# Sums of X's squares over partitions as two rounded products for all tokens at once, and a rearranged ple stage

**Profile.** One profiled execution on the slowest core, in us unless ns is written; L12 is line 12 of the kernel. 1 busy time (PEld: TensorE's weight loads), 2 busy tenths in 40 slices (PEclk: granted clock), 3 DMA queues, 4 the chain that ended last, 5 costly groups with the idle time before them and its releaser, 6 DMA issues.

```text
span 2862.8 us, 35361 instructions
## 1 busy us (share of the span) xinstructions
PE 2832.0 (99%) x14250; PEld 2365.8 (83%) x14250; DVE 1551.5 (54%) x2281; ACT 1161.9 (41%) x1835; POOL 36.6 (1%) x38
## 2 busy tenths in 40 slices
PE   8999999999999999999999999999999999999999
PEld 7888897598888898888976788888887889888887
DVE  5443466755442575442567564433765756756437
ACT  4232253653232563232536543223654545332235
POOL 0000000000000000000000000000001100000000
PEclk9999999999999999999999999999999999999999
DMA  4333323033333223333232223333232223332331
GB/s 151 96 96 101 124 63 78 31 96 104 99 100 96 82 82 110 96 96 97 80 98 52 89 82 96 99 99 111 74 92 79 91 82 96 103 103 96 103 118 60
DMA packets 201154, 264.94 MB, mean 93 GB/s; under 512 B 34720, under 2 KB 154400, under 8 KB 200992
## 3 DMA queue, kind: packets, MB, share of 16 engines
q1 hardware_dynamic: 200848, 262.50, 30.1%
q10 hardware_dynamic: 144, 0.19, 0.0%
HBM read 258.44 MB, written 2.10 MB: 91 GB/s over the span
## 4 chain that ended last, share of the span: by engine, by line
PE 91%; DVE 5%; ACT 2%; issue 1%; DMA 1%; SPq 0%; ACTq 0%; DVEq 0%
PE banks L542 28%; PE banks L543 28%; PE banks L544 28%; PE banks L950 1%; DVE WL L441 1%; PE banks L972 1%; ACT WH L436 1%; PE banks L1009 1%; PE banks L961 1%; DVE Y L1729 1%; DVE HL L1646 0%; DVE X L1735 0%; PE banks L1013 0%; DMA raw<-in_w_o 0%; ACT HH L1195 0%
## 5 line engine op out<-in xcount | busy, mean ns | idle before, releaser
L542 PE MATMUL banks<-HH,WH 128*128 128x512 f32 (+1 forms) x3160 | 1150.8, 364 | 22.7 <-DVE HL L1646 16.1
L543 PE MATMUL banks<-HH,WL 128*128 128x512 f32 (+1 forms) x3160 | 1141.2, 361 | 0.0
L544 PE MATMUL banks<-HL,WH 128*128 128x512 f32 (+1 forms) x3160 | 1140.9, 361 | 0.0
L441 DVE TENSOR_TENSOR WL<-raw,WH 128x1024 fp32r<-128x1024 f32 (+1 forms) x482 | 581.4, 1210 | 1000.7 <-ACT WH L436 1000.0
L436 ACT ACTIVATE WH<-raw 128x1024 fp32r<-128x1024 f32 (+1 forms) x482 | 500.9, 1043 | 1022.8 <-PE banks L544 806.5
L542 PEld LDWEIGHTS banks<-HH,WH 128*128 128x128 f32 x3160 | 597.7, 189 | 125.1 <-issue 18.5
L543 PEld LDWEIGHTS banks<-HH,WL 128*128 128x128 f32 x3160 | 597.8, 189 | 90.9 <-issue 1.0
L544 PEld LDWEIGHTS banks<-HL,WH 128*128 128x128 f32 x3160 | 597.6, 189 | 90.7
L542 PE MATMUL banks<-HIDH,WH 128*128 128x512 f32 (+1 forms) x1056 | 377.7, 358 | 0.0
L544 PE MATMUL banks<-HIDL,WH 128*128 128x512 f32 (+1 forms) x1056 | 376.8, 357 | 0.0
L543 PE MATMUL banks<-HIDH,WL 128*128 128x512 f32 (+1 forms) x1056 | 376.8, 357 | 0.0
(11 more groups left out here) (256 smaller groups left out, 1945.7 us busy)
## 6 DMA issues: line engine op xcount, KB each, us to landing
raw<-in_w_up SPq DMA_DIRECT2D x264, 256.0 KB, 3.1
raw<-in_w_down SPq DMA_DIRECT2D x112, 512.0 KB, 3.5
raw<-in_w_gate SPq DMA_DIRECT2D x168, 256.0 KB, 2.8
raw<-in_w_in SPq DMA_DIRECT2D x68, 512.0 KB, 3.7
raw<-in_w_ple_gate SPq DMA_DIRECT2D x24, 512.0 KB, 3.7
raw<-in_w_out SPq DMA_DIRECT2D x16, 512.0 KB, 3.8
raw<-in_w_rg_out SPq DMA_DIRECT2D x8, 512.0 KB, 3.5
raw<-in_w_o SPq DMA_DIRECT2D x8, 512.0 KB, 3.5
```

The costliest lines, as they stand in the source:

```text
L441: e.tensor_tensor(WL[tile_of[u]][:, 0:n], raw[raw_of(u)][:, 0:n], WH[tile_of[u]][:, 0:n].bitcast(F32), ALU.subtract).then_inc(*low.done((u,)))
L542: e.matmul(o, wh, ah, start=start, stop=False, skip_group_check=skip)
L543: e.matmul(o, wl, ah, start=False, stop=False, skip_group_check=skip)
L544: return e.matmul(o, wh, al, start=False, stop=stop, skip_group_check=skip)
```

**Timings so far.**

- median of 3 runs: 2865.32 us (2865.1 to 2866.89)
- profiled execution, its own time: 2864.94 us
- its span: 2862.8 us
- TensorE matmul busy: 2832.0 us, 99%
- VectorE busy: 1551.5 us, 54%
- ScalarE busy: 1161.9 us, 41%
- chain that ended last: TensorE 91%, VectorE 5%, ScalarE 2%
- granted TensorE clock: 0.999
- TensorE waiting for HL (L1646): 16.1 us in 5 waits, the longest 11.0
- L560, ones x sums of squares: x44 records (two for each matmul), 377 ns median

**Computes.**

```python
def rmsnorm(x, g):
    return x * lax.rsqrt(jnp.mean(x * x, axis=-1, keepdims=True) + EPS) * g

def swiglu(x, w_gate, w_up, w_down):
    return (jax.nn.silu(x @ w_gate) * (x @ w_up)) @ w_down

# ffn
x = x + 0.5 * rmsnorm(swiglu(rmsnorm(x, g_pre), w_gate, w_up, w_down), g_post)
# ple, first block
h = rmsnorm(x, g_ple_pre)
e = jax.nn.sigmoid(h @ w_ple_gate) * (p @ w_ple_proj)
x = x + rmsnorm(e, g_ple_post)
# ple, second block (the last stage)
gate = jax.nn.sigmoid(rms_norm(x, g_ple_gate) @ w_ple_gate)
x = x + gate * rms_norm(p @ w_ple_proj, g_ple_post)
```

**Patch.** The sums of both halves are folded in one VectorE instruction into TZ (the two G tiles). ScalarE copies the fold to XSH in fp32r (the high part), VectorE subtracts it to get XSL (the low part), and TensorE multiplies both, 512 columns each, with ones in fp32r. There is one such pair of matmuls per stage; in ffn and mixer stages it stands in the second group, in ple stages where the two old ones stood. R is then made in one Ln and one Exp of 512 columns. In the ple stages before the last, the squares of the first four output chunks are taken and summed 512 wide, the first gate's sigmoid comes ahead of the last weight split, the sum over partitions of the first half's output squares comes one unit of weights earlier, and the output scale of the first half, the update of X and the remaining gates are put in another order on ScalarE and VectorE. In mix2 the fourth chunk's gates come ahead of one weight split.

```diff
-        TOTAL_X = [G[0], G[1]]
+        XSH = hid_tile("XSH", [P, T], 26, F32R)
+        XSL = at("XSL", [P, T], F32R, g_at + 6 * KB)
+        SQ_WIDE = [hid_tile(f"SQ_WIDE{i}", [P, T], 24 + 2 * i) for i in range(2)]
+        TOTAL_X = [TZ[:, h, :] for h in range(2)]
...
-        def tensor_x_squares(e, s, h):
-            e.wait_ge(*vec.at("x_sum", s, h))
-            if s == 0 and h == 0:
-                e.wait_ge(*consts_in.at("consts"))
-            e.matmul(ps[7][:, part(h)], ones, TOTAL_X[h][:, part(0)], start=True, stop=True).then_inc(*pe.done(
-                ("x_squares", s, h)))
+        def tensor_x_squares(e, s):
+
+            if s == 0:
+                e.wait_ge(*act.at("round_ones"))
+            elif STAGES[s] != "ple":
+                e.wait_ge(*(vec.at("gated", s - 1, 1, 7) if STAGES[s - 1] == "ple" else y_at(s - 1, 1, 7)))
+            e.wait_ge(*vec.at("x_sum_low", s))
+            e.matmul(ps[7][:], round_ones[:], XSH[:], start=True, stop=False)
+            e.matmul(ps[7][:], round_ones[:], XSL[:], start=False, stop=True).then_inc(*pe.done(("x_squares", s)))
...
@@ tensor_first_group
-                if h == 0:
-                    if s:
-                        e.wait_ge(*(vec.at("gated", s - 1, 1, 7) if STAGES[s - 1] == "ple" else y_at(s - 1, 1, 7)))
-                    tensor_x_squares(e, s, 0)
...
@@ tensor_first_gates, both_squares (ple)
                 e.wait_ge(*act.at("embedding", s, 7))
-                for h in range(2):
-                    tensor_x_squares(e, s, h)
+                tensor_x_squares(e, s)
...
@@ tensor_ple
-                        if h and i == 1 and kp == 1:
+                        if h and i == 1 and kp == 0:
                             tensor_first_squares(e, s)
...
         def scalar_x_scale(e, s):
-            for h in range(2):
-                e.wait_ge(*pe.at("x_squares", s, 1 if STAGES[s] == "ple" else h))
-                inverse_root(e, R[:, part(h)], ps[7][:, part(h)], D, *(("x_scale", s) if h else ("x_scale", s, 0)))
+            e.wait_ge(*pe.at("x_squares", s))
+            inverse_root(e, R[:], ps[7][:], D, "x_scale", s)
+
+        def scalar_x_sum_high(e, s):
+            e.wait_ge(*vec.at("x_sum", s))
+            e.activation(two(XSH), TZ[:, :, part(0)], ACT.Copy).then_inc(*act.done(("x_sum_high", s)))
...
@@ scalar_ple
+            def wide_square(n):
+
+                e.wait_ge(*vec.at("y", s, 1, n))
+                if n == 3:
+                    e.wait_ge(*vec.at("y_sum", s, 1, 1))
+                e.activation(SQ_WIDE[1 - n % 2][:] if n else U[0][:], Y[:, n, :], ACT.Square).then_inc(*act.done(
+                    ("y_square", s, 0, n), ("y_square", s, 1, n)))
+            scalar_x_sum_high(e, s)
             split_high(e, held_units[s][1])
             scalar_x_scale(e, s)
             split_high(e, held_units[s][2])
+            scalar_sigmoid(e, s, 0, slice(0, T), ("gate", s, 0))
             split_high(e, held_units[s][3])
-            for n in range(4):
+            for n in range(1, 4):
                 scalar_sigmoid(e, s, n, slice(0, T), ("gate", s, n))
             for n in range(4):
-                square(0, n)
+                wide_square(n)
             split_high(e, units[0])
-            for n in range(4):
-                square(1, n)
             gate(0, 4)
             split_high(e, units[1])
             gate(0, 5)
             square(0, 4)
-            for n in (6, 7):
-                gate(0, n)
-                square(0, n - 1)
+            gate(0, 6)
+            square(0, 5)
+            split_high(e, units[2])
+            gate(0, 7)
+            square(0, 6)
             square(0, 7)
-            split_high(e, units[2])
-            gate(1, 4)
-            square(1, 4)
-            split_high(e, units[3])
             ln_exp_table(e)
             scalar_y_scale(e, s, 0, 0)
-            for m in range(3):
-                scalar_input(e, s + 1, 0, m)
-                if m:
-                    square(1, 4 + m)
-                gate(1, 5 + m)
+            gate(1, 4)
+            scalar_input(e, s + 1, 0, 0)
+            square(1, 4)
+            gate(1, 5)
+            split_high(e, units[3])
+            scalar_input(e, s + 1, 0, 1)
+            square(1, 5)
+            gate(1, 6)
+            scalar_input(e, s + 1, 0, 2)
+            square(1, 6)
+            gate(1, 7)
             square(1, 7)
...
@@ vector_x_sum
-            if m == 3:
-                e.wait_ge(*vec.at("x_pairs", s, h, 3))
-                e.tensor_tensor(total[:, part(0)], total[:, part(0)], total[:, part(1)], ALU.add).then_inc(*vec.done(
-                    ("x_sum", s, h)))
+            if m == 3 and h == 1:
+                for half in range(2):
+                    e.wait_ge(*vec.at("x_pairs", s, half, 3))
+                e.tensor_tensor(TZ[:, :, part(0)], TZ[:, :, part(0)], TZ[:, :, part(1)], ALU.add).then_inc(*vec.done(
+                    ("x_sum", s)))
+
+        def vector_x_sum_low(e, s):
+            e.wait_ge(*act.at("x_sum_high", s))
+            e.tensor_tensor(two(XSL), TZ[:, :, part(0)], two(XSH).bitcast(F32), ALU.subtract).then_inc(*vec.done(
+                ("x_sum_low", s)))
...
@@ vector_ple
-            for u in held_units[s][1:]:
-                split_low(e, u)
+            vector_x_sum_low(e, s)
+            split_low(e, held_units[s][1])
             e.wait_ge(*act.at("x_scale", s))
-            for n in range(4):
-                vector_gate(e, s, n, slice(0, T), s, n)
+            wide_gate(0)
+            split_low(e, held_units[s][2])
+            wide_gate(1)
+            wide_gate(2)
+            split_low(e, held_units[s][3])
+            wide_gate(3)
...
+            gate(1, 4)
             split_low(e, units[2])
-            gate(1, 4)
+            vector_update(e, s, 0, 0)
+            gate(1, 5)
             gated(1, 4)
+            vector_update(e, s, 0, 1)
+            gated(1, 5)
+            gate(1, 6)
             split_low(e, units[3])
-            for m in range(3):
-                vector_update(e, s, 0, m)
-                if m:
-                    gated(1, 4 + m)
-                gate(1, 5 + m)
+            vector_update(e, s, 0, 2)
+            gated(1, 6)
+            gate(1, 7)
```

More of the change, by code:

```diff
@@ L245, in build_program @@
         rope_at = take(4 * KB)
+        consts_at = cursor[0]
         consts = sb("consts", [P, CONSTS])
+        round_ones = at("round_ones", [P, P], F32R, consts_at + 4 * 5 * P)
         par = sb("par", [P, 2 * 75 + 92 + 120])
@@ L402, in y_squares @@
                 if STAGES[s] == "ple":
-                    order = [(h, n) for first in (0, 4) for h in range(2) for n in range(first, first + 4)]
+                    yield from ((s, 0, n) for n in range(4, DC))
                 else:
-                    order = [(h, n) for h in range(2) for n in range(DC)]
-                yield from ((s, h, n) for h, n in order if n and not (STAGES[s] == "ple" and h and n > 3))
+                    yield from ((s, h, n) for h in range(2) for n in range(1, DC))
         y_order = list(y_squares())
@@ L588, in tensor_second_squares @@
                 tensor_y_squares(e, s, 1, bank)
-        def tensor_second_x_squares(e, s):
-            e.wait_ge(*act.at("x_scale", s, 0))
-            tensor_x_squares(e, s, 1)
         def tensor_group(e, s, name, units, cols, banks, free, after=None, early=None):
@@ L739, in tensor_ffn @@
                 tensor_group(e, s, f"gate_up{g}", [W[s, "gu", g, kp] for kp in range(4)], cols, group_banks(g), free,
-                             early=(lambda: tensor_second_x_squares(e, s)) if g == 1 else None)
+                             early=(lambda: tensor_x_squares(e, s)) if g == 1 else None)
             tensor_last_rows(e, s, [W[s, "down", k] for k in range(2 * n_groups)],
@@ L867, in tensor_mix @@
             tensor_first_group(e, s, "in0", wide, rows_free(s - 1))
-            in_group(1, wide, range(4, 7), second_free(s - 1), {3: keys_rope}, lambda: tensor_second_x_squares(e, s))
+            in_group(1, wide, range(4, 7), second_free(s - 1), {3: keys_rope}, lambda: tensor_x_squares(e, s))
             in_group(2, wide, range(4), [[vec.at("in", s, 0, b)] for b in range(4)], {1: turn_values})
@@ L1122, in tensor_mix2 @@
             in_group(1, range(4, DC), second_free(s - 1) + [[act.at("x_scale", s)]],
-                     early=lambda: tensor_second_x_squares(e, s))
+                     early=lambda: tensor_x_squares(e, s))
             in_group(2, range(4), read(0), {0: pair(0), 2: pair(2)})
@@ L1179, in scalar_y_square @@
                 target = SQY[i % 2][:]
-                if i >= 2:
+                if STAGES[s] == "ple" and n < 6:
+                    e.wait_ge(*vec.at("y_sum", s, 1, 3))
+                elif i >= 2:
                     e.wait_ge(*vec.at("y_sum", *y_order[i - 2]))
@@ L1269, in scalar_start, with scalar_masks @@
                     scalar_input(e, 0, i // 2, m)
+            scalar_masks(e)
+        def scalar_masks(e):
```

(46 more changed lines are left out.)

**After the run.** Run time stayed within half a per cent, down by 0.48%.

The changed kernel takes 2852.35 us (2851.31 to 2852.81) against 2865.32: ratio 0.9952, 95% interval 0.9938 to 0.9966. The profiled spans are 2850.2 and 2862.8 us, 12.6 us apart.

A forecast was written before the change was run, and what follows sets the result against it. The matmul engine, busy for 99% of the span, was taken to bound the kernel. Gains of 3.2 us in eight stages and 2.2 in two ple stages, less 1.9 in the last, gave -3.5 us: 2861.9 us, range 2858.8 to 2865.3.

The forecast's parts named there:

- the one that put the second mixer at the 0.40 us of its cheaper sums: Second mixer, counted among 8 feed-forward and mixer stages: the pair comes about 5 us after the last fold, 0.40 us gained.
- The ple stages: Two ple stages before the last: each gains 0.40 + 2.6 - 1.6 - 0.3 = 1.1 us, together 2.2.
- waits for HL: Behind a ple stage: the rearranged schedule removes most of TensorE's 2.6 us wait for the next stage's inputs, leaving 0.3.
- a new wait for XSL: In a ple stage: wider fold, copy and subtraction ahead of the pair bring a new wait of 1.6 us.
- The last stage: Last stage, already waiting 0.49 us for its fold: the longer chain lands whole on the path, 1.9 us lost net.
- Eight ffn and mixer stages at 0.40 each: Feed-forward and mixer stages: the pair comes about 5 us after the last fold, nothing waits, 8 x 0.40 = 3.2 us gained.

**Why the prediction of 2861.9 us was wrong.**

The kernel took 2852.35 us, 13 less than the 2865.32 before; the spans are 12.6 us apart. By stages that is 7.3 us from two moves in the second mixer, 4.8 from the two ple stages before the last, 3.4 from the cheaper sums in the eight ffn and mixer stages, less 2.9 in the last stage. The prediction summed 3.2 for the eight stages, 2.2 for the two ple stages and a loss of 1.9 in the last: 3.5 us.

**The main cause, not in the sum: 7.3 us in the second mixer.** The step that failed is the one that put the second mixer at the 0.40 us of its cheaper sums and gave two small moves there no term: ScalarE's sigmoids of the fourth chunk ahead of a weight split, and VectorE's evictions ahead of a scan input and of the same split. The second isn't in the account of the change above, and neither hunk is among the lines of the diff shown, but both are in the whole diff. In that mixer TensorE stood still for 5.28 us and then ran 4.0 us at a granted clock of 0.50, 2.0 us lost, because VectorE had the evictions of a finished product group behind a scan input and a weight split that both went back to TensorE's own last matmul. With only these two moves made to the old kernel the span fell from 2862.8 to 2855.6 us (ratio 0.9969, 0.9957 to 0.998); with VectorE's move alone to 2855.8; with ScalarE's alone (one execution) the wait was still 4.04 us and the span 2863.3. The wait stood in the trace of the kernel before, in the list of TensorE's waits, as "issue: 5.3", the longest but one, and no row of the prediction has it. A wait that is put down to "issue" only says that no releaser was found; the release here was the eviction of the first bank (start 2149.88, 0.69 us), which ends within 0.1 us of TensorE's next start at 2150.66.

**The ple stages: right in mechanism, under-sized.** The step said 1.1 us each: 0.40 for the cheaper pair of sums and 2.6 - 0.3 for waits for HL, the low part of the next stage's inputs, less 1.6 for a new wait for XSL, the low part of the folded sum. The stages gave 2.4 each. The new wait was there and sized right, 1.43 us idle and 1.66 between the starts of neighbouring matmuls beyond their normal distance. The other terms were too small: the waits that went are 2.88 us by the distance of the starts (2.10 and 0.78, against 1.94 and 0.62 us idle), not 2.6; none of it remained, where 0.3 was kept; and a stall of 0.4 us at the stage's first gate products went, which the prediction did not look at. These terms make 2.0 us; the other 0.4 is spread over the matmuls around them and was not traced to a cause. With the new ple order alone, the old sums kept, the two stages gave 3.24 and 2.77 us and the kernel took 2859.09 us against 2866.02. So the order, and not the later arrival of TensorE, delivers the inputs.

**The last stage: mechanism right, the clock missed.** The step said 1.9 us lost, as fold, copy and subtraction all land on the path. The loss was 2.9. The wait was 2.72 us instead of 0.49, which less 0.40 for the cheaper pair is 1.8, as forecast; but behind it TensorE ran at 0.53 of its clock for 3.4 us, some 1.6 us lost (an estimate: the 2.5 us that the old pair gives back, less a wait 1.36 us shorter and plus the 0.40 of the dearer pair), and stalls of 0.5 earlier in the stage went. With the last stage's sums put back to the old pair the wait was 1.36 us, the clock stayed at 1.00 and the stage gave back 2.5 us (span 2847.2 against 2850.2).

**Eight ffn and mixer stages at 0.40 each: right.** They gave 0.13 in the first and 0.43 to 0.51 in the others, 3.4 in all against 3.2 (in the second mixer it is what is left of the 7.76 us beside the 7.33 that the two moves gave alone). The first stage's figure is within what the start varies: with only the second mixer or only the ple order changed, kernels whose first stage is the old one were 0.14 and 0.26 us behind at its end.

**Removing a wait, and who pays for a slow clock.** The price of the slow stretches was no term of the prediction. "TensorE: Matmul & The Clock Gate" of the Trainium skill, in "HAM oscillation — how this bites in real kernels", says that TensorE falls back to the slower of its two clocks when it waits for data between bursts of matmuls, and that this costs half of the slow time. The windows agree: 4.0 us at 0.50 behind a wait of 5.28. By that sentence alone the mixer's wait would have been worth over 5.28 us.

What the new sums are worth by themselves: with nothing else changed the ratio was 1.0003 (0.9994 to 1.0013). The 3.4 us of cheaper products go to the waits for XSL and to the lower clock behind the last one. The gain of this change comes from the two reorderings, 7.3 us in the mixer and 5.9 in the ple stages; their sum, 13.2, is over the 12.6 of the whole change, so the sums' share is zero or slightly less.

**What to carry to other kernels.**

On a kernel whose matmul engine is busy for 99%, list every wait of that engine first and put each hunk of the diff against the list, the smallest hunk too: here 7.3 of 12.6 us came from two moved lines. Where evictions stand in an engine's program behind a weight split that needs the same product group's end, and the next group needs the banks, the matmul engine waits for itself, as it did here for 5.28 us; put the evictions first. A product made cheaper by a longer chain of preparation gains only where TensorE reaches it late enough: 5 us between fold and product in the kernel before left the whole gain of 0.4 us, and next to no slack brought a wait of 1.7.

**What the runs showed of the hardware that was not expected.**

- The same wait can cost its length or more. A wait of 1.93 to 1.96 us for HL was followed by full clock in both ple stages of the kernel before and of the one with both mixer moves, and in both ple stages by 3.4 us at the lower clock with the new sums alone. With only one of the mixer moves it was followed by full clock in the first ple stage and by 3.4 us at the lower clock in the second, though these programs are the same as the kernel before up to there. So the length of the wait alone doesn't decide it. Waits of 1.36 and 1.43 us were followed by no slow stretch, those of 2.72, 4.04 and 5.28 us always by one.
- A shorter wait need not be a gain: 1.24 us taken from the mixer's wait brought 0.19. The clock was at its lower level for 6.8 us in either case, and only what of it lay inside the wait was free: 2.7 us with the long wait, 0.9 with the short one.
- Two fp32 products of 256 columns held TensorE for 0.86 us, two rounded ones of 512 columns for 0.46, twice the columns in about half of the time.
